# Depthwise convolutions of tiles 1 and 2 moved from VectorE to GpSimd, with the gathers of keys and values split around them

## Chip, cores and metric

The kernel runs on one core of one Trainium2 chip, as one launch. Its metric is the device time in microseconds, from the first to the last work of the launch; the median of several runs is given. The engines are TensorE (PE: matrix products; PEld is its weight load), VectorE (DVE), ScalarE (ACT), GpSimd (POOL) and SyncE (SP, which only issues DMAs). Each engine takes its own instructions in the order written; semaphores order the engines against each other.

## The reference

One step of a decoder layer serves 2048 tokens of a prompt and 64 tokens of eight samples with the same weights. What is computed, cut to the parts that the change touches:

```python
hn = rmsnorm(h, g_mix)
q, k, v, qi, ki, wi, glu = project(hn, pos, w_in, g_ik, b_ik)      # glu: 512 channels
a = attn_fn(q, qi, wi, k, v, ki)            # each query: index scores, top 256 keys, softmax over those
c, conv_state = causal_dwconv(glu, conv_prev, w_dw, b_dw)          # depthwise, 31 taps along the tokens
c = jax.nn.silu(layernorm(c, g_cln, b_cln))
h = h + jnp.concatenate([a, c], axis=-1) @ w_out
hn = rmsnorm(h, g_ffn)
u, ffn_state = causal_dwconv(hn @ w_up, ffn_prev, w_fc, b_fc)      # depthwise, 3 taps, 5632 channels
h = h + (jax.nn.silu(u[..., :D_FF]) * u[..., D_FF:]) @ w_down
gate = jax.nn.sigmoid(rmsnorm(h, g_ple) @ w_ple_gate)
h = h + (p @ w_ple) * gate                  # then the final rmsnorm gives y
```

The sample's keys, values and index keys of the past lie in pages of a cache (256 pages in use) and are found by a page table.

## The kernel before

**Tiles.** The prompt is cut into four tiles of 512 tokens, features on the partitions. Tile 3 is "wide": from its output projection on it carries the 64 sample tokens too. All data are float32. SBUF is one large "arena" in which buffers of different stages share places.

**Order of a tile's work.** For tile t: attention in four blocks of 128 queries (two halves of the heads each), output projection of t, then the input projection of tile t+1 (queries, keys, values, index queries and keys, and four pairs that give the GLU output of the convolution group), then the feed-forward of t: 12 pairs of up-projection column groups, half of the down projection, 10 more pairs, the other half, and the gate with the per-layer embedding. So the convolution input of tile t+1 is there before the feed-forward of tile t begins, and its result is needed late in the attention of tile t+1, when PE forms the mean over the channels (`conv_mean`, behind the seventh half block in tiles 1 and 2, at the start in tile 3).

**The index selection rides in the feed-forward.** The scores of the next tile's queries are formed ("index": PE products, ACT relu, DVE weighted sums, lines 2205 to 2210), the 256th largest score is found bit by bit in 32 tries (`find_bit`, lines 2167 to 2179), and a mask is written (`not_selected`). These steps are a queue, handed out by a planner (`make_plan`, lines 206 to 258): each place in the order (up, down, gate, value, ...) has room for so many nanoseconds of DVE, and the planner takes steps from the head of the queue while room is left. In tiles 1 and 2 the queue ends with 31 "tap" steps, each four DVE instructions of the depthwise convolution (`conv_tap`, line 2128: product with one tap's weight, added to the sum). Tile 1's taps come to lie in the feed-forward of tile 0, from its pair 20 to its gate; tile 2's lie in the gate of tile 1's feed-forward and in six value places of tile 2's own attention. Tile 0's taps are DVE's too, during its input projection.

**Tile 3's convolution is POOL's.** `conv` (lines 886 to 903) multiplies one tap into a buffer TERM (line 898) and adds it to the sum (line 901), 120 times, after 4 first multiplications. It runs under the feed-forward of tile 2.

**What DVE does in the feed-forward beside that.** For each column group: two taps of the 3-tap convolution (line 2441), for each pair the gated product (line 2457), for each output group of the down projection an addition to the residual (line 2412).

**POOL's order.** POOL issues most loads and stores and takes them strictly in order. After the sample's kept rows are stored (lines 934 and 935) it gathers the keys and values of the sample's 256 pages, key and value page in turn (`gather`, lines 869 to 878, one DMA of 64 KB each, eight pages to a turn of a loop). Then, for each tile: stores its keys and values, loads the next rope tables, waits for the tile's final norm, stores its output, and loads the residual input of the next tile into the same buffer H (line 986). The addition of the output projection (line 2412) waits for that load.

**Places.** The page table lies where TERM of tile 3 lies, so `conv` waits for the gathers (`kv_got`). The second half of the masked scores of tile 2 (`masks`, line 2302) is written over the same place, so DVE waits there for `kv_got` as well.

Of the kernel before, what the change touches and what calls it, by code (L numbers as in the profile page):

```python
# [18 lines left out]
DEC_B = 8  # L19
# [186 lines left out]
def make_plan(blocks):  # L206
# [8 lines left out]
    for g in range(N_TILES):  # L215
        mine = blocks[4 * g:4 * g + 4]
        queue = []
        if g == 0:
            queue += [("index", blk.b, u) for blk in mine if blk.selects for u in range(4 * blk.nch)]
        for blk in mine:  # L220
            if blk.selects:
                if g:
                    queue += [("index", blk.b, u) for u in range(4 * blk.nch)]
                queue += [("try", blk.b, k) for k in range(TRIES)]
                queue += [("select", blk.b, 0)]
        if g in (1, 2):
            queue += [("tap", mine[0].b, k) for k in range(CONV_W)]

        def cost(step):
            blk = blocks[step[1]]  # L230
            if step[0] == "tap":
                return 2980
            if step[0] == "index":
                return 2 * blk.widths[step[2] % blk.nch] + 340
            return blk.e + 680 if step[0] == "try" else 13 * blk.e // 2 + 1000

        left = 0
        for slot in slots(g, mine):
            more, units = room(slot, g, mine)
            left = min(left, 0) + more  # L240
            plan.setdefault(slot, [])
            while queue:
                step = queue[0]
                if slot[0] == "due":
                    if step[0] == "tap" or step[1] > slot[1]:
                        break
                elif slot[0] == "score" and step[0] == "tap":
                    break
                elif left <= 0 or not more or (step[0] == "index" and not units):
                    break  # L250
                left -= cost(step)
                units -= step[0] == "index"
                plan[slot].append(queue.pop(0))
        assert not queue
        for slot in slots(g, mine):
            if slot[0] in ("due", "score", "value"):
                assert all(step[0] != "index" for step in plan[slot])
# [22 lines left out]
def build(nc, a, out):  # L280
    ctx = ExitStack()
    with ctx:
# [83 lines left out]
        PLEIN = view(MORE + 2048, [2, TILE])  # L366
        CARS = view(MORE + 3072, [2 * FT, DEC_B * 2])
        CV = ROPE
        TERM = view(MORE + 3072, [TILE])
        H = view(MORE + 3072 + 2 * FT * 2 * DEC_B, [KT_D, TILE])  # L370
        PTAB = BIG[0:1, MORE + 3072:MORE + 3072 + DEC_B * N_PAGES].bitcast(I32)

# [476 lines left out]
        def _(pl):  # L849
# [35 lines left out]

            def conv(t):

                pl.wait_ge(kv_got, 16 * 2 * DEC_B * N_PAGES)
                pl.wait_ge(rope_done, 10 * (t.q + 1))
                pl.wait_ge(glu_done, 4 * (t.q + 1))  # L890
                for j in range(4):
                    pl.tensor_scalar(CV[:, j, :], t.glu(j)[:, 0, 0:TILE], DWW[:, j, 0:1], DWB[:, 0, j:j + 1],
                                     ALU.mult, ALU.add).then_inc(pool_step, 1)

                for u in range(4 * (CONV_W - 1)):
                    k, j = 1 + u // 4, u % 4
                    pl.wait_ge(pool_step, 4 + u)
                    pl.tensor_scalar(TERM, t.glu(j)[:, 0, k:k + TILE], DWW[:, j, k:k + 1], None, ALU.mult)\  # L898
                        .then_inc(pool_term, 1)
                    pl.wait_ge(pool_term, u + 1)  # L900
                    pl.tensor_tensor(CV[:, j, :], CV[:, j, :], TERM, ALU.add).then_inc(pool_step, 1)  # L901
                pl.wait_ge(pool_step, 4 * CONV_W)
                pl.sem_inc(conv_out, 4)

            def keys_out(t):
# [27 lines left out]
            pl.wait_ge(cs_full, 4 * (sample.c + 1))  # L933
            pl.dma_start(KEPT, KEEP_E[:, :]).then_inc(spilled, 16)
            pl.dma_start(KEPT_NF, NFs_E[:, :]).then_inc(spilled, 16)
            gather(("k", "v"), 0, DEC_B * N_PAGES, kv_got)
            for t in tiles:
                g = t.g
                if g:
                    keys_out(t)  # L940
                    if g == 2:

                        pl.wait_ge(t_full, t.mine[-1].turns)
                        pl.dma_start(PLEIN[:, :, :], a["p_t"][:, :, t.cols]).then_inc(ple_in, 16)
                    if not t.wide:
                        next_rope(t)
                if t.wide:

                    pl.wait_ge(glu_done, 4 * t.q + 4)
# [15 lines left out]
                    pl.wait_ge(so_full, 8)  # L965
                    pl.dma_start(PLEw[:, :, :], a["p_t"][:, :, t.fcols]).then_inc(ple_in, 16)

                if g == 2:
                    conv(tiles[3])
                if t.wide:  # L970
                    pl.wait_ge(up_in, 2 * FT * N_TILES)
                    pl.dma_start(out["ffn_p"], CAR[:, :, :]).then_inc(io_out, 16)
# [11 lines left out]
                if g + 2 < N_TILES:  # L984
                    nxt = tiles[g + 1]
                    pl.dma_start(H[:, :, :], a["x_t"][:, :, nxt.cols]).then_inc(xh_full, 16)
                    if g == 0:
                        pl.dma_start(PLEIN[:, :, :], a["p_t"][:, :, nxt.cols]).then_inc(ple_in, 16)
            pl.wait_ge(io_out, stored)
            pl.wait_ge(keys_stored, 48 * N_TILES)  # L990
            pl.wait_ge(cs_out, 112)
# [978 lines left out]
        def _(ve):  # L1970
# [288 lines left out]
            def selection(slot):  # L2259

                for what, b, u in plan.get(slot, []):
# [4 lines left out]
                        sample_select()  # L2266
                        continue
                    blk = blocks[b]
                    if what == "tap":
                        conv_taps(tiles[blk.g], u, u + 1)  # L2270
                        continue
                    S, e = SC[:, blk.at:blk.at + blk.e], blk.e
                    if what == "index":
                        if u == 0 and (blk.i == 0 or not blocks[b - 1].selects):
# [27 lines left out]
            def masks(units, i):  # L2302
# [9 lines left out]
                if i == 1 and blk.g == 2:  # L2312

                    ve.wait_ge(kv_got, 16 * 2 * DEC_B * N_PAGES)
                for j in (2 * jj, 2 * jj + 1):
                    if i == 1 and blk.g == 3 and j == 3:

# [339 lines left out]
```

## Time and profile before

| | us |
|---|---|
| median of 3 runs | 4252.46 |
| lowest and highest run | 4251.48, 4258.03 |
| span of the profiled execution, first to last instruction | 4247.4 |
| median less that span | 5.1 |
| PE busy in the profiled execution | 3950.2 |
| DVE busy | 2656.8 |
| ACT busy | 1086.0 |
| POOL busy | 802.8 |

The profile is of one execution, and of that execution only the span is on the page; the median of the runs stands 5.1 us above it. Busy times are unions over the span, so an engine's idle time in a window is the window less its busy time. A share of the whole span says little about one stage: the windows below are cut by the start of DVE's gated products (line 2457) and residual additions (line 2412). A row of the windows view has start and end, length, then the busy time of PE, PEld, DVE, ACT and POOL (number of instructions in brackets), the granted TensorE clock as a share of full speed, the DMA engines' busy share and GB/s. F0, F1 and F2 name the windows from the first to the last gated product of the feed-forward of tiles 0, 1 and 2; E0 and E1 the rest of the feed-forward of tiles 0 and 1; A2 the attention of tile 2. "Idle before, releaser" says how long an engine stood idle ahead of an instruction, and what ended it.

### The profile page before, as it was taken

The page shows a single profiled execution, that of the slowest core. Times are in us where ns is not written, and L with a number is a line of the kernel's source. Part 1 is how long each engine was busy: PE and PEld are TensorE (multiplying, and loading weights), DVE is VectorE, ACT ScalarE, POOL GpSimd, SP SyncE. Part 2 cuts the span into 40 slices and gives each one's busy share as a digit, 9 for nine tenths or more (in the row PEclk, how much of TensorE's full clock was granted, in tenths as well). Part 3 has the DMA queues.
Part 4 walks back from the last instruction along what each step waited for, and adds up shares of the span by engine and source line. Part 5 has one row for each costly group of instructions (what it writes and reads, how often), then busy time and mean ns, then how long its engine had stood idle before and what let it go on. Part 6 is the DMA issues. An engine that isn't in the chain of part 4 may idle for free.

```text
span 4247.4 us, 40412 instructions
## 1 busy us (share of the span) xinstructions
PE 3950.2 (93%) x13224; PEld 2023.6 (48%) x13224; DVE 2656.8 (63%) x4869; ACT 1086.0 (26%) x2166; POOL 802.8 (19%) x1089
## 2 busy tenths in 40 slices
PE   8978889999989999999989999999989889999997
PEld 3633344444444444444444444334334447777775
DVE  6785877889654368887785449999688421321213
ACT  1124102212144122122155122222125541220211
POOL 5440005555000000000000019996000000000000
PEclk9979999999999999999999999999999999999998
DMA  4352114445221111122110212121210093112121
GB/s 145 122 138 80 60 60 145 146 146 162 75 91 46 64 70 60 65 79 71 64 56 35 79 52 77 54 70 65 69 66 12 1 272 107 68 60 74 67 80 44
DMA packets 157636, 349.76 MB, mean 82 GB/s; under 512 B 21488, under 2 KB 103920, under 8 KB 135824
## 3 DMA queue, kind: packets, MB, share of 16 engines
q1 hardware_dynamic: 124112, 274.74, 19.3%
q0 software_dynamic: 33344, 72.68, 5.8%
q8 instruction: 105, 1.72, 0.2%
q14 instruction: 75, 0.61, 0.0%
HBM read 334.33 MB, written 55.16 MB: 92 GB/s over the span
## 4 chain that ended last, share of the span: by engine, by line
PE 78%; DVE 14%; ACT 4%; issue 2%; DMA 1%; SPq 0%; POOL 0%; DVEq 0%; ACTq 0%; POOLq 0%
PE ps L1041 34%; PE ps L1039 16%; PE ps L1054 12%; DVE t_t L2173 5%; PE ps L1218 3%; PE ps L1258 3%; PE ps L1269 3%; PE ps L1102 2%; DVE arena L2441 1%; DVE arena L2128 1%; PE ps L1405 1%; PE ps L1078 1%; DVE threshold_tried L2177 1%; ACT arena L1646 1%; PE ps L1062 1%
## 5 line engine op out<-in xcount | busy, mean ns | idle before, releaser
L1041 PE MATMUL ps<-arena,weight_ring 128*128 128x512 f32 x3936 | 1725.3, 599 | 34.9 <-DVE arena L2457 16.6
L1041 PEld LDWEIGHTS ps<-arena,weight_ring 128*128 128x128 f32 x3936 | 751.8, 192 | 997.8 <-issue 968.7
L2173 DVE TENSOR_SCALAR_CACHE_REDUCE t_t<-arena,threshold_tried 128x384 bf16<-128x384 f32 (+13 forms) x448 | 661.8, 1477 | 10.9
L1039 PE MATMUL ps<-arena,weight_ring 128*128 128x288 f32 x2592 | 637.2, 409 | 16.4 <-DVE arena L1985 11.1
L1039 PEld LDWEIGHTS ps<-arena,weight_ring 128*128 128x128 f32 x2592 | 495.5, 191 | 155.5 <-issue 12.7
L1054 PE MATMUL ps<-arena,weight_ring 128*128 128x512 f32 (+1 forms) x1360 | 520.3, 545 | 3.9 <-DVE arena L2063 3.5
L2441 DVE SCALAR_TENSOR_TENSOR arena<-arena,ffn_conv_w 128x512 f32<-128x512 f32 x352 | 281.9, 801 | 338.5 <-ACT ffn_carry L1906 244.7
L1054 PEld LDWEIGHTS ps<-arena,weight_ring 128*128 128x128 f32 x1360 | 251.8, 205 | 264.9 <-issue 259.7
L1890 ACT COPY arena<-ffn_carry 128x2 f32<-128x2 f32 x176 | 33.9, 192 | 1176.5 <-PE ps L1041 816.2
L2412 DVE TENSOR_TENSOR arena<-arena,ps 128x512 f32<-128x512 f32 (+1 forms) x96 | 67.3, 701 | 329.4 <-PE ps L1039 197.4
L981 POOL DMA_DIRECT2D out_y<-arena x3 | 2.7, 895 | 1321.1 <-DVE arena L1985 1152.4
L2128 DVE SCALAR_TENSOR_TENSOR arena<-glu,dw_w,arena 128x512 f32<-128x512 f32 x360 | 246.5, 745 | 2.0
L1258 PE MATMUL ps<-const_mats,arena 128*128 128x128 f32 x1088 | 177.3, 292 | 56.6 <-ACT arena L1757 51.1
L898 POOL TENSOR_SCALAR arena<-glu,dw_w 128x512 f32<-128x512 f32 x120 | 213.1, 1776 | 11.8
L1773 ACT COPY squares<-ps 128x512 f32<-128x512 f32 x272 | 155.2, 585 | 227.2 <-PE ps L1258 227.0
L1269 PE MATMUL ps<-squares,arena 128*64 128x256 f32 x1088 | 179.7, 409 | 19.8 <-ACT squares L1773 19.7
L1218 PE MATMUL ps<-arena 64*128 64x512 f32 (+3 forms) x640 | 168.4, 612 | 29.3 <-DVE neg_max L2296 28.5
L1102 PE MATMUL ps<-arena 64*128 64x512 f32 (+3 forms) x608 | 145.3, 588 | 53.1 <-ACT arena L1646 52.6
L1258 PEld LDWEIGHTS ps<-const_mats,arena 128*128 128x128 f32 x1088 | 118.3, 144 | 155.3 <-issue 86.7
L1590 ACT ACTIVATE squares<-arena 128x512 f32<-128x512 f32 (+1 forms) x131 | 75.7, 593 | 429.8 <-DVE arena L2412 270.1
L1646 ACT ACTIVATE arena<-ps 128x1024 f32<-128x1024 f32 (+3 forms) x152 | 135.0, 920 | 187.4 <-PE ps L1102 116.4
L901 POOL TENSOR_TENSOR arena<-arena 128x512 f32<-128x512 f32 x120 | 163.8, 1365 | 10.0
(229 smaller groups left out, 3653.4 us busy)
## 6 DMA issues: line engine op xcount, KB each, us to landing
weight_ring<-in_w_pairs SPq DMA_DIRECT2D x165, 1024.0 KB, 4.8
weight_ring<-in_w_down SPq DMA_DIRECT2D x64, 704.0 KB, 4.1
gathered_k<-in_k_t POOLq DMA_DIRECT2D x256, 64.0 KB, 2.1
gathered_v<-in_v_t POOLq DMA_DIRECT2D x256, 64.0 KB, 2.1
arena<-gathered_k SPq DMA_DIRECT2D x64, 256.0 KB, 5.5
arena<-gathered_v SPq DMA_DIRECT2D x64, 256.0 KB, 3.3
arena<-in_x_t SPq DMA_DIRECT2D x8, 1024.0 KB, 9.7
gathered_idx<-in_idx_t POOLq DMA_DIRECT2D x256, 32.0 KB, 2.0
```

Of the source, the lines that this page charges most:

```text
L898: pl.tensor_scalar(TERM, t.glu(j)[:, 0, k:k + TILE], DWW[:, j, k:k + 1], None, ALU.mult)\
L1039: ins = mm(bank[:, half, :], w, src[:, half, :], start=start, stop=stop)
L1041: ins = mm(bank, w, src, start=start, stop=stop)
L1054: ins = mm(bank[:, 0:t.n], w[:, m, k, :], src[:, k, 0:t.n], start=k == 0, stop=k == KT_D - 1)
L1102: ins = mm(PS[:, bank + m, 0:w], QI[r, hp, blk.rows], KIT[r, c * TILE:c * TILE + w], start=True, stop=True)
L1218: ins = mm(PS[:, bank + m, 0:w], Q[r, j, blk.rows], KT[r, c * TILE:c * TILE + w], start=True, stop=True)
L1258: ins = nc.tensor.transpose(PP[k % 2][:, (2 * kv + jl) * P:(2 * kv + jl + 1) * P], pr[:, kv, kc * P:(kc + 1) * P], mat["ident"])
L1269: ins = mm(PP[2 + jj][64 * kv:64 * kv + 64, 0:2 * P], V[:, kc, 64 * kv:64 * kv + 64], PT[:, (p0 + kc) % 2, kv * 2 * P:(kv + 1) * 2 * P], s ...
L1646: A.activation(R[:, g % 2, :, 0:w], PS[:, bank:bank + 2, 0:w], ACT.Relu).then_inc(l_read, 1)
L2128: W.scalar_tensor_tensor(out=xc, in0=w, scalar=DWW[:, j, k:k + 1], in1=xc, op0=ALU.mult, op1=ALU.add).then_inc(conv_step, 1)
L2173: step(W.tensor_scalar(junk, S, TRY[:, :].bitcast(F32), 0.0, ALU.is_ge, ALU.add, accum_out=COUNT[:, :]))
L2441: ins = W.scalar_tensor_tensor(out=tc[:, 0:TILE], in0=ub[:, k:k + TILE], scalar=FCW[:, col, k:k + 1], in1=tc[:, 0:TILE], op0=ALU.mult, op1 ...
```

## The change

The planner no longer hands out taps for tiles 1 and 2, and DVE no longer computes them. POOL's `conv` is now called for tiles 1, 2 and 3, each time in the pass of POOL's loop that belongs to the tile before, that is under that tile's feed-forward. Each call has its own buffer for the scaled tap and its own counts on the semaphores; the sum goes to the place where DVE had it for tiles 1 and 2.

POOL's order around it: in the pass of tile 0 it stores tile 1's keys and values, loads the rope tables of tile 2, convolves tile 1 and then gathers the key pages alone; it stores tile 0's output and loads tile 1's residual; then it gathers the value pages. In the pass of tile 1 it stores tile 2's keys and values and convolves tile 2. Tile 1's convolution waits for the stores of the kept rows (`spilled`) in place of the gathers; tile 2's waits for both gathers. DVE has one wait more: at the second half of tile 2's first masks, for the end of tile 2's convolution, as that convolution's buffer lies there.

```diff
--- before.py
+++ after.py
@@ -223,13 +223,9 @@
                     queue += [("index", blk.b, u) for u in range(4 * blk.nch)]
                 queue += [("try", blk.b, k) for k in range(TRIES)]
                 queue += [("select", blk.b, 0)]
-        if g in (1, 2):
-            queue += [("tap", mine[0].b, k) for k in range(CONV_W)]
 
         def cost(step):
             blk = blocks[step[1]]
-            if step[0] == "tap":
-                return 2980
             if step[0] == "index":
                 return 2 * blk.widths[step[2] % blk.nch] + 340
             return blk.e + 680 if step[0] == "try" else 13 * blk.e // 2 + 1000
@@ -242,10 +238,8 @@
             while queue:
                 step = queue[0]
                 if slot[0] == "due":
-                    if step[0] == "tap" or step[1] > slot[1]:
+                    if step[1] > slot[1]:
                         break
-                elif slot[0] == "score" and step[0] == "tap":
-                    break
                 elif left <= 0 or not more or (step[0] == "index" and not units):
                     break
                 left -= cost(step)
@@ -366,7 +360,7 @@
         PLEIN = view(MORE + 2048, [2, TILE])
         CARS = view(MORE + 3072, [2 * FT, DEC_B * 2])
         CV = ROPE
-        TERM = view(MORE + 3072, [TILE])
+        TERMS = {1: view(TILE * 3, [TILE]), 2: view(MORE + 3072, [TILE]), 3: view(MORE + 3072, [TILE])}
         H = view(MORE + 3072 + 2 * FT * 2 * DEC_B, [KT_D, TILE])
         PTAB = BIG[0:1, MORE + 3072:MORE + 3072 + DEC_B * N_PAGES].bitcast(I32)
 
@@ -885,21 +879,25 @@
 
             def conv(t):
 
-                pl.wait_ge(kv_got, 16 * 2 * DEC_B * N_PAGES)
+                term, s0, t0 = TERMS[t.g], 4 * CONV_W * (t.g - 1), 4 * (CONV_W - 1) * (t.g - 1)
+                if t.g == 1:
+                    pl.wait_ge(spilled, 32)
+                else:
+                    pl.wait_ge(kv_got, 16 * 2 * DEC_B * N_PAGES)
                 pl.wait_ge(rope_done, 10 * (t.q + 1))
                 pl.wait_ge(glu_done, 4 * (t.q + 1))
                 for j in range(4):
-                    pl.tensor_scalar(CV[:, j, :], t.glu(j)[:, 0, 0:TILE], DWW[:, j, 0:1], DWB[:, 0, j:j + 1],
+                    pl.tensor_scalar(t.conv_sum(j), t.glu(j)[:, 0, 0:TILE], DWW[:, j, 0:1], DWB[:, 0, j:j + 1],
                                      ALU.mult, ALU.add).then_inc(pool_step, 1)
 
                 for u in range(4 * (CONV_W - 1)):
                     k, j = 1 + u // 4, u % 4
-                    pl.wait_ge(pool_step, 4 + u)
-                    pl.tensor_scalar(TERM, t.glu(j)[:, 0, k:k + TILE], DWW[:, j, k:k + 1], None, ALU.mult)\
+                    pl.wait_ge(pool_step, s0 + 4 + u)
+                    pl.tensor_scalar(term, t.glu(j)[:, 0, k:k + TILE], DWW[:, j, k:k + 1], None, ALU.mult)\
                         .then_inc(pool_term, 1)
-                    pl.wait_ge(pool_term, u + 1)
-                    pl.tensor_tensor(CV[:, j, :], CV[:, j, :], TERM, ALU.add).then_inc(pool_step, 1)
-                pl.wait_ge(pool_step, 4 * CONV_W)
+                    pl.wait_ge(pool_term, t0 + u + 1)
+                    pl.tensor_tensor(t.conv_sum(j), t.conv_sum(j), term, ALU.add).then_inc(pool_step, 1)
+                pl.wait_ge(pool_step, s0 + 4 * CONV_W)
                 pl.sem_inc(conv_out, 4)
 
             def keys_out(t):
@@ -933,17 +931,25 @@
             pl.wait_ge(cs_full, 4 * (sample.c + 1))
             pl.dma_start(KEPT, KEEP_E[:, :]).then_inc(spilled, 16)
             pl.dma_start(KEPT_NF, NFs_E[:, :]).then_inc(spilled, 16)
-            gather(("k", "v"), 0, DEC_B * N_PAGES, kv_got)
             for t in tiles:
                 g = t.g
-                if g:
+                if t.wide:
                     keys_out(t)
+                elif g:
                     if g == 2:
 
                         pl.wait_ge(t_full, t.mine[-1].turns)
                         pl.dma_start(PLEIN[:, :, :], a["p_t"][:, :, t.cols]).then_inc(ple_in, 16)
-                    if not t.wide:
                         next_rope(t)
+                if not t.wide:
+                    after = tiles[g + 1]
+                    if not after.wide:
+                        keys_out(after)
+                    if g == 0:
+                        next_rope(after)
+                    conv(after)
+                    if g == 0:
+                        gather(("k",), 0, DEC_B * N_PAGES, kv_got)
                 if t.wide:
 
                     pl.wait_ge(glu_done, 4 * t.q + 4)
@@ -965,8 +971,6 @@
                     pl.wait_ge(so_full, 8)
                     pl.dma_start(PLEw[:, :, :], a["p_t"][:, :, t.fcols]).then_inc(ple_in, 16)
 
-                if g == 2:
-                    conv(tiles[3])
                 if t.wide:
                     pl.wait_ge(up_in, 2 * FT * N_TILES)
                     pl.dma_start(out["ffn_p"], CAR[:, :, :]).then_inc(io_out, 16)
@@ -986,6 +990,7 @@
                     pl.dma_start(H[:, :, :], a["x_t"][:, :, nxt.cols]).then_inc(xh_full, 16)
                     if g == 0:
                         pl.dma_start(PLEIN[:, :, :], a["p_t"][:, :, nxt.cols]).then_inc(ple_in, 16)
+                        gather(("v",), 0, DEC_B * N_PAGES, kv_got)
             pl.wait_ge(io_out, stored)
             pl.wait_ge(keys_stored, 48 * N_TILES)
             pl.wait_ge(cs_out, 112)
@@ -2266,9 +2271,6 @@
                         sample_select()
                         continue
                     blk = blocks[b]
-                    if what == "tap":
-                        conv_taps(tiles[blk.g], u, u + 1)
-                        continue
                     S, e = SC[:, blk.at:blk.at + blk.e], blk.e
                     if what == "index":
                         if u == 0 and (blk.i == 0 or not blocks[b - 1].selects):
@@ -2312,6 +2314,7 @@
                 if i == 1 and blk.g == 2:
 
                     ve.wait_ge(kv_got, 16 * 2 * DEC_B * N_PAGES)
+                    ve.wait_ge(conv_out, 4 * (blk.g + 1))
                 for j in (2 * jj, 2 * jj + 1):
                     if i == 1 and blk.g == 3 and j == 3:
```

## Rows read from the trace of the kernel before

**Rows 1.** The page: span, busy time by engine (part 1), chain by engine (part 4).
```profile
span 4247.4 us, 40412 instructions
...
PE 3950.2 (93%) x13224; PEld 2023.6 (48%) x13224; DVE 2656.8 (63%) x4869; ACT 1086.0 (26%) x2166; POOL 802.8 (19%) x1089
...
PE 78%; DVE 14%; ACT 4%; issue 2%; DMA 1%; SPq 0%; POOL 0%; DVEq 0%; ACTq 0%; POOLq 0%
```

**Rows 2.** Windows in the order F0, F1, F2, E0, E1, A2 (columns above).
```profile
654.00:1055.00 401.00, 392.12 (x952) 170.10 (x952) 340.84 (x733) 93.31 (x217) 235.06 (x481) 0.99 0.47 147
1565.00:1973.00 408.00, 396.32 (x984) 170.03 (x982) 343.12 (x593) 102.75 (x225) 0.00 (x0) 1.00 0.19 67
2550.00:2971.00 421.00, 395.84 (x968) 170.39 (x966) 401.03 (x517) 98.80 (x221) 364.79 (x232) 0.98 0.19 65
1055.00:1213.00 158.00, 151.25 (x344) 66.21 (x346) 104.61 (x154) 17.48 (x26) 7.44 (x16) 0.97 0.23 77
1973.00:2131.00 158.00, 151.63 (x342) 66.39 (x344) 119.38 (x184) 17.48 (x26) 0.00 (x0) 0.96 0.20 69
2131.00:2312.00 181.00, 157.56 (x940) 74.73 (x936) 128.27 (x303) 100.08 (x162) 4.06 (x6) 0.96 0.09 32
```

**Rows 3.** DVE groups by line and shape, 1547 to 1950 (count, busy us, mean ns, idle).
```profile
L2441 DVE SCALAR_TENSOR_TENSOR arena<-arena,ffn_conv_w 128x512 f32<-128x512 f32 x80 | 59.9, 749 | 37.7 <-ACT ffn_carry L1908 36.2
...
L2210 DVE SCALAR_TENSOR_TENSOR arena<-arena,idx_head_w 128x512 f32<-128x512 f32 x28 | 21.0, 752 | 1.0
...
L2208 DVE SCALAR_TENSOR_TENSOR arena<-arena,idx_head_w 128x512 f32<-128x512 f32 x21 | 15.7, 747 | 2.2 <-ACT arena L1646 2.2
...
L2457 DVE TENSOR_TENSOR arena<-arena 128x512 f32<-128x512 f32 x20 | 13.8, 692 | 1.1 <-ACT arena L1911 0.5
...
L2412 DVE TENSOR_TENSOR arena<-arena,ps 128x512 f32<-128x512 f32 x8 | 5.5, 688 | 14.8 <-PE ps L1041 14.8
```

**Rows 4.** The same, 2540 to 2930, with tile 3's convolution on POOL.
```profile
L2441 DVE SCALAR_TENSOR_TENSOR arena<-arena,ffn_conv_w 128x512 f32<-128x512 f32 x76 | 75.0, 989 | 12.6 <-ACT ffn_carry L1908 11.2
...
L2210 DVE SCALAR_TENSOR_TENSOR arena<-arena,idx_head_w 128x512 f32<-128x512 f32 x24 | 27.5, 1145 | 0.8
...
L2208 DVE SCALAR_TENSOR_TENSOR arena<-arena,idx_head_w 128x512 f32<-128x512 f32 x18 | 21.4, 1190 | 0.0
...
L2457 DVE TENSOR_TENSOR arena<-arena 128x512 f32<-128x512 f32 x18 | 21.1, 1172 | 0.6
...
L2412 DVE TENSOR_TENSOR arena<-arena,ps 128x512 f32<-128x512 f32 x8 | 5.4, 679 | 0.3 <-PE ps L1041 0.3
```

**Rows 5.** POOL groups by line, 2530 to 2940.
```profile
L898 POOL TENSOR_SCALAR arena<-glu,dw_w 128x512 f32<-128x512 f32 x120 | 213.1, 1776 | 11.8
L901 POOL TENSOR_TENSOR arena<-arena 128x512 f32<-128x512 f32 x120 | 163.8, 1365 | 10.0
```

**Rows 6.** Line 877: duration min/median/max, first and last start of the gathers.
```profile
L877 POOL DMA_DIRECT2D gathered_idx<-in_idx_t x256: 486/486/598, 22.5 to 286.1; - x128
...
L877 POOL DMA_DIRECT2D gathered_v<-in_v_t x256: 486/486/756, 642.5 to 1064.0; - x128
```

**Rows 7.** A2: PE's waits for masking (total, times, longest); line 2128; timeline.
```profile
PE ps L1218 <- DVE neg_max L2296: 8.2, 5, 3.5
...
L2128 DVE SCALAR_TENSOR_TENSOR arena<-glu,dw_w,arena x80: 739/743/749, 2131.9 to 2265.1; 128x512 f32<-128x512 f32 x80
...
2131.92 2.73 DVE L2128 SCALAR_TENSOR_TENSOR arena<-glu,dw_w,arena 128x512 f32<-128x512 f32 x4
```

**Rows 8.** Timeline (start, length) of line 935, 986, 2412; landing of line 986's load.
```profile
638.66 0.55 POOL L935 DMA_DIRECT2D kept_selection<-arena  x1
...
1241.01 0.91 POOL L986 DMA_DIRECT2D arena<-in_x_t  x1 [6.91 <-DMA out_y<-arena]
...
1352.12 0.68 DVE L2412 TENSOR_TENSOR arena<-arena,ps 128x512 f32<-128x512 f32 x1
...
arena<-in_x_t POOLq DMA_DIRECT2D x1, 2048.0 KB, 10.1
```

## The prediction

> **What bounds the kernel now.** I read the page first. TensorE (PE) is busy 93% of the span and carries 78% of the chain that ended last, VectorE (DVE) 14% [rows 1]. So a change on DVE or GpSimd (POOL) counts only where PE stands idle for it, and I went from the page to windows of the stages concerned. F0, F1, F2 are the stretches from the first to the last gated product (line 2457) of the feed-forward of tiles 0, 1, 2; E0 and E1 the rest of it in tiles 0 and 1 (second half of the down projection, gate); A2 is tile 2's attention.
>
> PE's idle time in each is the window less PE's busy time [rows 2]: F0 401.0 - 392.1 = 8.9 us, F1 408.0 - 396.3 = 11.7, F2 421.0 - 395.8 = 25.2, E0 158.0 - 151.3 = 6.7, E1 158.0 - 151.6 = 6.4, A2 181.0 - 157.6 = 23.4. The reader is to see one thing above all: F1 and F2 give PE the same work (396.3 and 395.8 us), but F2 is 13 us longer, and F2 is the one stretch of the three in which POOL computes (364.8 us busy), because tile 3's depthwise convolution already runs there. DVE is 85% busy in F0, 84% in F1 and 95% in F2. The change turns F0 and F1 into stretches like F2.
>
> **What the convolution on POOL does to DVE.** The groups of DVE by line in F1 [rows 3] and F2 [rows 4] show what grows: the two-input operations on SBUF. Line 2441 goes from 749 to 989 ns, 2457 from 692 to 1172, 2210 from 752 to 1145, 2208 from 747 to 1190. Line 2412, which has one input in PSUM, stays at 688 and 679. In F2 that is 76 x 0.240 + 18 x 0.480 + 24 x 0.393 + 18 x 0.443 = 18.2 + 8.6 + 9.4 + 8.0 = 44 us of DVE for the full-width operations, beside which PE idles 25.2 - 11.7 = 13.5 us more: 0.31 us of PE per us of DVE.
> The Trainium skill, "SBUF — State Buffer", section "Who interferes with whom", says that a DVE instruction with two SBUF inputs contends with a GpSimd instruction that reads SBUF, and that the later of the two blocks fully rather than shares. Which lines grow and which don't agrees with it. If every such DVE operation met a running POOL operation by that rule, the sum would be another one; that is the third rival below.
>
> **The change, part by part.**
> *Taken from DVE.* 31 taps x 4 channel groups for each of two tiles, 248 instructions of about 0.743 us [rows 7], 184 us in all. Where do they lie? The plan is a queue with the taps last, so all index, threshold and selection steps keep their slots. Tile 1's taps fill E0 and the last slots of F0; tile 2's fill E1 and A2. In E0 and E1 PE idles 6.7 and 6.4 us with 100 and 44 taps of the plan beside it: PE is hardly kept by them, and I take 0 there (bounds: 0, and the 6.4 to 6.7 us of each). In A2 80 taps take 59.5 us of DVE, but PE waits for the masking behind them only 8.2 us over five waits [rows 7]; four taps of 2.73 us stand directly ahead of the first mask of A2. I take a gain of 7 us: the 8.2 less one wait of under a microsecond that no tap precedes. Bounds: 0, and all 23.4 us of PE's idle time in A2. Late next in A2 are ScalarE's exponentials and copies of the transposed probabilities, which it waits for already.
>
> *Added to POOL.* One convolution is 120 multiplications and 120 additions, 213.1 + 163.8 us busy with 21.8 us of gaps [rows 5], and four first multiplications of under 1.8 us: about 402 us. Tile 1's can start when the kept rows have been stored: issue at 638.7 [rows 8], and POOL issues tile 1's stores and a rope load meanwhile, so about 645 (655 at most, if that store takes the residual's 10 us); it ends about 1047 and covers nearly all of F0. Its cost is DVE's growth in F0. By the code F0 has 88 operations of line 2441, 22 of 2457, 20 full-width ones of 2210 and 15 of 2208: 88 x 0.240 + 22 x 0.480 + 20 x 0.393 + 15 x 0.443 = 21.1 + 10.6 + 7.9 + 6.6 = 46 us of DVE, by 0.31 some 14 us of PE. The last slots of F0 lose 20 taps (15 us of DVE) and can catch up a little: I take 12. Tile 2's covers F1 from about 1589 on (below): 80 x 0.240 + 20 x 0.480 + 28 x 0.393 + 21 x 0.443 = 49 us of DVE by the counts of [rows 3], by 0.31 15 us of PE. Bounds for both: 0, if DVE's idle time (60 us in F0, 65 in F1) took it all; 46 and 49, if PE waited for every microsecond. I take 12 and 15 because F2 is the nearest row there is: same work on PE, same plan, same convolution.
>
> *Moved: the gathers.* Before, keys and values go together, 512 transfers in turn from 642 to 1064 [rows 6]. They are bound by POOL's issuing: 256 index pages, eight to a turn as in the split version, took 264 us. So the keys run from 1047 to about 1311, in E0, the attention of tile 1 and a bit of its output projection. Then POOL, which takes its work in order, stores tile 0's output (0.9 us of issue, some 7 to land) and loads tile 1's residual: issue at about 1319 instead of 1241.0, landing 10.1 us later [rows 8], at 1329. The first addition to that residual ran at 1352.1 [rows 8] and moves to 1364 with F0's 12 us. Cover: 23 to 35 us; cost 0, and microsecond for microsecond if the cover is gone. The values then run from about 1321 to 1585, so tile 2's convolution starts at about 1589, 24 us into F1's window, and ends about 1991, in E1. What waits for it is the second half of A2's masks (the added wait; the rest of A2's masks is queued behind it on DVE) and the channel mean late in A2; A2 begins at 2131 before any shift, 140 us later. Cost 0, and if that cover were gone, microsecond for microsecond. DMA: in F0 the gathers double the traffic (147 against 67 GB/s [rows 2]) while PE idles less than in F1, so gathers beside weight loads cost nothing there, and I cost them at nothing under the projections of tiles 1 and 2.
>
> *Order of stores.* Tile 1's and 2's keys and values are stored earlier, the rope rows of tile 2 are loaded earlier; nothing waits for the stores, and the loads have hundreds of microseconds. Cost 0.
>
> **Sum.** +12 (F0) + 15 (F1) - 7 (A2) + 0 = +20 us. The profiled span is 4247.4; the median of the runs, 4252.46, is 5.1 above it, which I keep as what lies around the span: 4267.4 in the profile, 4272.5 in the median. No change that this kernel's runs can tell is within 0.2%, 8.5 us.
>
> **Rivals.**
> 1. *DVE's slack swallows it; faster.* Place: F0 and F1. DVE is idle 60 and 65 us there, more than the 46 and 49 that are added, and PE may run two column pairs ahead. Where each slot's growth is less than the slot's idle time, PE loses nothing, and A2 decides: from a gain of 8.5 us there the kernel is faster, and at 14 us, twice my value and within the 23.4, it takes 4238. Against it: F2 would have had slack too, 65 us by F1's measure, and PE idled 13.5 us more. Between this and the forecast lies no change: F0 and F1 cost up to 15 us together.
> 2. *The residual comes late.* If convolution and key gather together need over 35 us more than 666 (POOL is held up by DVE as well, and its longest waits are in no row of F0), tile 1's additions wait, then its output projection. At 60 us more: +25 on top of the forecast, 4297. For it: POOL's order is strict, and two long steps now stand ahead of that load. Against: the cover.
> 3. *Every two-input operation is blocked.* POOL would be busy 380 of 402 us, 94%; half of its mean operation (1.57 us) is 0.79, so 0.74 us for each of the 145 operations counted in F0 and 149 in F1: 107 and 110 us of DVE. Less 60 and 65 us of slack, some 92 us on the path: 4338 with A2's gain. This is what the full block of the page "SBUF — State Buffer" (Trainium skill, section "Who interferes with whom") would come to if each met one. Against it: line 2441's mean grew by 0.24 and not 0.74.
>
> **Chances and range.** Forecast 0.62 (own range 4262 to 4286), rival 1 0.13, no change between them 0.12, rival 2 0.08, rival 3 and anything larger 0.05. Range for 8 in 10: 4248 to 4296, which leaves out most of rival 1 and all of rival 3. Faster 0.13, same 0.12, slower 0.75.
>
> **What the profile after would show.** Line 2128 loses 240 instructions; lines 892, 898 and 901 triple. In F0 and F1 line 2441 is near 0.98 us and 2457 near 1.1; PE's idle time there is near 21 and 27 us; if it stays at 9 and 12, rival 1 holds. A2 shrinks by about 7 us, and PE's waits for masking there almost vanish. The residual of tile 1 lands before its first addition; a DVE wait for that load says rival 2. No wait for the convolution's end appears in A2. I am wrong in kind if F0 and F1 don't grow, or if something beside them and A2 moves by over 5 us.

## The result, and the profile after

The changed kernel takes 4307.44 us (median of 4 runs, 4302.42 to 4308.76) against 4251.97 for the kernel before in the same runs: ratio 1.0125, interval 1.0111 to 1.0140, that is 1.25% slower. The forecast had the sign, and the places, but 4272.5 for the time and 4296 for the top of the range. The profiled execution took 4302.42 us, 1.5 us above its span.

The page after, as [rows 1]: span, busy time by engine, chain by engine.
```profile
span 4300.9 us, 41551 instructions
...
PE 3970.6 (92%) x13224; PEld 2032.5 (47%) x13224; DVE 2624.6 (61%) x4621; ACT 1088.2 (25%) x2166; POOL 1553.6 (36%) x1577
...
PE 64%; DVE 28%; ACT 4%; issue 3%; DMA 2%; SPq 0%; POOL 0%; DVEq 0%; ACTq 0%; POOLq 0%
```
PE has the same 13224 matmuls, and DVE is busy 32 us less in all, yet DVE's share of the chain doubles from 14% to 28%. Where that happens is to be seen in the windows after, cut and ordered as [rows 2] (columns: stretch, length, busy PE, PEld, DVE, ACT, POOL, granted clock, DMA share, GB/s); the last one ends at the first output addition of tile 2.
```profile
659.00:1079.00 420.00, 396.40 (x952) 171.37 (x952) 389.06 (x718) 94.01 (x217) 377.69 (x271) 0.97 0.21 70
1588.00:2029.00 441.00, 404.13 (x984) 172.79 (x982) 412.05 (x592) 103.40 (x225) 384.33 (x254) 0.97 0.19 65
2600.00:3023.00 423.00, 397.15 (x967) 170.79 (x965) 400.32 (x515) 98.81 (x221) 363.44 (x232) 0.97 0.19 65
1079.00:1236.00 157.00, 150.64 (x342) 66.04 (x344) 33.10 (x45) 17.47 (x26) 72.25 (x149) 0.97 0.43 132
2029.00:2188.00 159.00, 152.30 (x342) 66.66 (x344) 91.88 (x141) 17.48 (x26) 0.00 (x0) 0.96 0.20 68
2188.00:2383.00 195.00, 177.35 (x989) 83.60 (x986) 86.14 (x234) 112.44 (x179) 3.29 (x4) 0.97 0.13 46
```
F0 grew from 401 to 420 us, F1 from 408 to 441; E0 and E1 kept their length although DVE lost 72 and 27 us of work there. Tile 2's attention up to that addition took 203 us before and takes 195, and PE's waits for masking in it fell from 8.2 [rows 7] to 2.0 us; the row before and the waits after:
```profile
2131.00:2334.00 203.00, 179.29 (x990) 84.17 (x987) 138.54 (x315) 112.95 (x180) 5.10 (x7) 0.97 0.13 47
...
PE ps L1223 <- DVE neg_max L2298: 2.0, 2, 1.1
```
These three, +19, +33 and -7.5, give 45 of the 53.5 us between the spans; the rest lies ahead of F0 (+4.7 to the first gated product), in F2 (+2.6) and between F2 and the first addition behind tile 3's attention (+2.6), where nothing was changed. Runs below with the same code in those places differ by as much, so I don't explain it.

DVE groups in F1 after, 1588 to 2029, as [rows 3] (line, shapes, count, busy us, mean ns, idle before them), and behind them the taps in F1 before, 1565 to 1973:
```profile
L2444 DVE SCALAR_TENSOR_TENSOR arena<-arena,ffn_conv_w 128x512 f32<-128x512 f32 x84 | 87.8, 1047 | 8.4 <-ACT ffn_carry L1913 6.9
L2178 DVE TENSOR_SCALAR_CACHE_REDUCE t_t<-arena,threshold_tried 128x1408 bf16<-128x1408 f32 x32 | 53.6, 1676 | 0.7
...
L2215 DVE SCALAR_TENSOR_TENSOR arena<-arena,idx_head_w 128x512 f32<-128x512 f32 x28 | 33.3, 1189 | 1.0
...
L2213 DVE SCALAR_TENSOR_TENSOR arena<-arena,idx_head_w 128x512 f32<-128x512 f32 x21 | 25.4, 1211 | 1.4 <-ACT arena L1651 1.4
L2460 DVE TENSOR_TENSOR arena<-arena 128x512 f32<-128x512 f32 x21 | 18.6, 888 | 1.2 <-ACT arena L1916 0.5
...
L2210 DVE TENSOR_SCALAR arena<-arena,idx_head_w 128x512 f32<-128x512 f32 x7 | 6.9, 989 | 0.0
L2415 DVE TENSOR_TENSOR arena<-arena,ps 128x512 f32<-128x512 f32 x8 | 5.4, 682 | 7.6 <-PE ps L1046 7.6
...
L2441 DVE SCALAR_TENSOR_TENSOR arena<-arena,ffn_conv_w 128x512 f32<-128x512 f32 x84 | 62.9, 749 | 34.9 <-ACT ffn_carry L1908 33.3
```
The lines of [rows 3] (numbers now 2444, 2215, 2213, 2460) are about as slow as those of [rows 4], the gated products less (888 ns against 1172); line 2415, with one input in PSUM, kept its 0.68 us. The idle time ahead of the taps of the 3-tap convolution fell from 34.9 to 8.4 us: DVE waits much less for others than before.

PE's waits in F1 after (for whom, us in total, times, longest):
```profile
PE ps L1107 <- ACT arena L1651: 33.5, 12, 9.3
```
This is all of PE's waiting there (8.0 us in F1 before), and it stands ahead of one thing: the index products. Their bank is freed by a ReLU on ACT (line 1651) into two buffers, which DVE's weighting (line 2215) frees. DVE does its work in one order, written by the planner, so when it is late with anything PE notices at the next index product.

POOL after: the keys' gather (first and last start) and the load of the residual (two loads; the first is tile 1's).
```profile
L871 POOL DMA_DIRECT2D gathered_k<-in_k_t x256: 486/486/638, 1044.0 to 1307.7; - x128
...
L990 POOL DMA_DIRECT2D arena<-in_x_t x2: 899/914/928, 1321.4 to 2215.6; - x2
```
Forecast were 1047 to 1311 and 1319. The load landed within 9.7 us, 44 us ahead of the first addition (1375.4), and DVE waited for neither the residual nor the convolution.

### The profile page after: what moved, and what is told of

The parts are those of the page before. It is cut to its first block, busy times and chain, and to the rows that moved or that the text cites. A ratio compares the mean times of both kernels' runs of the same rounds, so it can differ in the third digit from the quotient of the medians.

```text
span 4300.9 us, 41551 instructions
## 1 busy us (share of the span) xinstructions
PE 3970.6 (92%) x13224; PEld 2032.5 (47%) x13224; DVE 2624.6 (61%) x4621; ACT 1088.2 (25%) x2166; POOL 1553.6 (36%) x1577
## 4 chain that ended last, share of the span: by engine, by line
PE 64%; DVE 28%; ACT 4%; issue 3%; DMA 2%; SPq 0%; POOL 0%; DVEq 0%; ACTq 0%; POOLq 0%
PE ps L1046 21%; PE ps L1044 15%; PE ps L1059 12%; DVE t_t L2178 10%; DVE arena L2444 4%; PE ps L1223 3%; PE ps L1263 3%; PE ps L1274 3%; DVE threshold_tried L2182 2%; PE ps L1107 2%; DVE bit_dropped L2180 1%; DVE arena L2460 1%; PE ps L1083 1%; PE ps L1410 1%; DVE arena L2235 1%
## 5 line engine op out<-in xcount | busy, mean ns | idle before, releaser
L896 POOL TENSOR_SCALAR arena<-glu,dw_w 128x512 f32<-128x512 f32 x360 | 632.6, 1757 | 35.4
L2444 DVE SCALAR_TENSOR_TENSOR arena<-arena,ffn_conv_w 128x512 f32<-128x512 f32 x352 | 330.1, 939 | 296.7 <-ACT ffn_carry L1911 244.2
L899 POOL TENSOR_TENSOR arena<-arena 128x512 f32<-128x512 f32 x360 | 488.3, 1356 | 30.1
L871 POOL DMA_DIRECT2D gathered_idx<-in_idx_t x256 | 125.0, 488 | 145.9 <-issue 145.3
```

The lines of the kernel that those rows point to most:

```text
L896: pl.tensor_scalar(term, t.glu(j)[:, 0, k:k + TILE], DWW[:, j, k:k + 1], None, ALU.mult)\
L899: pl.tensor_tensor(t.conv_sum(j), t.conv_sum(j), term, ALU.add).then_inc(pool_step, 1)
L2444: ins = W.scalar_tensor_tensor(out=tc[:, 0:TILE], in0=ub[:, k:k + TILE], scalar=FCW[:, col, k:k + 1], in1=tc[:, 0:TILE], op0=ALU.mult, op1 ...
```

## The experiments

Theory after the result: POOL's reading slows DVE, and a late DVE holds PE at the index products. Rivals: gathers, orders or POOL's writes cost something themselves; or every microsecond of DVE growth costs PE a fixed share, wherever it falls. Lengths of F0 and F1 below are from gated product to gated product; the rows are cut to whole microseconds. The edits are cut to the lines that matter.

**e1, only the first tap of tiles 1 and 2 on POOL** (the other 30 taps left out):
```diff
+taps = CONV_W if t.wide else 1
-for u in range(4 * (CONV_W - 1)):
+for u in range(4 * (taps - 1)):
```


> The changed kernel with 30 of the 31 taps of tiles 1 and 2 left out on POOL (their convolution is incomplete); order of stores, loads and gathers as in the change. Theory A (what the change costs is the convolution running on POOL beside DVE's two-input operations; PE then waits for DVE, and its granted clock falls for short stretches after such waits): F0 near 400 us and F1 near 408, as before the change, A2 still 7 us shorter, median 4242 to 4248. Theory B (one convolution costs the 13.5 us by which F2 exceeded F1, and the rest of the 55 us comes from what else moved, the gathers and POOL's order above all): F0 and F1 together still some 25 us longer than before, median near 4270.


Measured: 4248.18 us, ratio to before 0.9987 (0.9977 to 0.9996); F0 401.3, F1 408.1, tile 2's attention -7.7. Everything else of the change, the split gathers and the moved stores and loads among it, costs nothing; the loss is the convolution on POOL alone. F0 and F1 of e1 and PE's waits in its F1:
```profile
659.00:1060.00 401.00, 392.06 (x952) 170.04 (x952) 331.04 (x718) 93.08 (x217) 122.21 (x250) 0.99 0.34 110
1571.00:1979.00 408.00, 396.34 (x984) 170.03 (x982) 343.14 (x593) 102.90 (x225) 0.00 (x0) 1.00 0.19 67
...
PE ps L1108 <- ACT arena L1652: 8.0, 13, 1.1
```

**e2, 700 memsets on POOL for each of the two convolutions** (which are left out but for the first tap):
```diff
+for u in range(0 if t.wide else MEMSETS):
+    pl.wait_ge(pool_term, t0 + u)
+    pl.memset(term, 0.0).then_inc(pool_term, 1)
```


> As the run with one tap, but POOL fills the time of each convolution of tiles 1 and 2 with 700 memsets of 128x512, some 0.5 us each, which write SBUF and read nothing (the convolution is incomplete). Theory A with reads as the cause: DVE's lines 2444 and 2460 stay at 0.75 and 0.69 us, and the median is that of the run with one tap within 5 us. If POOL's writes hold DVE up too: those lines near 0.95 and 1.1 us, median 4290 to 4310.


Measured: 4249.97 us, ratio 0.9995 (0.9986 to 1.0005). F0 and F1 of e2 (columns as above):
```profile
658.00:1060.00 402.00, 392.07 (x952) 170.06 (x952) 333.41 (x718) 93.84 (x218) 362.64 (x686) 0.99 0.20 69
1571.00:1979.00 408.00, 396.10 (x983) 169.90 (x981) 345.99 (x593) 102.94 (x225) 351.34 (x661) 1.00 0.22 75
```
POOL is nearly as busy as with the convolution, and DVE grows by 2 to 3 us in place of 58 and 69 (against 331.0 and 343.1 in e1). So neither POOL's being busy nor its writing slows DVE; reading SBUF is what the convolution does beside that. A memset is also shorter (0.5 us) and computes nothing, and no run parts these from the reading. The Trainium skill names the reading: by "SBUF — State Buffer", section "Who interferes with whom", a DVE instruction with two SBUF inputs contends with a GpSimd instruction that reads SBUF, not with one that only writes it.

**e3, the kernel before with only the first tap of tile 3's convolution on POOL**:
```diff
-for u in range(4 * (CONV_W - 1)):
+for u in range(0):
```


> The kernel before with 30 of 31 taps of tile 3 left out on POOL (its convolution is incomplete). It gives F2 without a convolution beside it. Theory A: comparing F2 with F1 hid part of the price, since F2 has fewer index products for PE and lost clock; F2 falls from 421 to 390-398, median 4222 to 4231. Theory B: F2 falls by the 13.5 us of the prediction, to 407 or 408, median near 4239.


Measured: 4236.9 us, ratio 0.9959 (0.9945 to 0.9973). F2 of e3:
```profile
2553.00:2956.00 403.00, 391.44 (x968) 169.06 (x966) 342.87 (x516) 98.51 (x221) 0.00 (x0) 1.00 0.20 68
```
So tile 3's convolution cost F2 18 us, not the 13.5 that I had read from F2 less F1, and it added 58 us to DVE, not 44. F2 fell between the two theories (390 to 398, and 407 or 408).

**e4, the kernel before, tile 3's convolution begun ten column pairs later**:
```diff
 if g == 2:
+    pl.wait_ge(up_act, FT * 2 + 10)
     conv(tiles[3])
```


> The kernel before with tile 3's convolution started later, when ten of the 22 column pairs of F2 are done; it then runs in the second part of F2 and in E2, where PE hardly waits for DVE. Theory A: the first part of F2 loses its growth, some 8 to 12 us, E2 does not grow; median 4240 to 4245. Theory B makes the same sign but less: the 13.5 us are spread over the 402 us of the convolution, 177 us of which now lie in E2: 6 us, median 4246.


Measured: 4256.53 us, ratio 1.0005 (0.9996 to 1.0015): nothing gained, and both theories missed. F2 and the rest of that feed-forward in e4:
```profile
2555.00:2972.00 417.00, 394.25 (x967) 169.86 (x965) 380.49 (x516) 98.91 (x221) 265.69 (x173) 0.98 0.19 66
2972.00:3156.00 184.00, 171.82 (x408) 72.15 (x410) 140.63 (x170) 32.88 (x42) 114.65 (x72) 0.95 0.20 65
```
F2 is 3.4 us shorter and the rest 8 us longer (184 against 176): the cost went along with the convolution. Against e3's F2 it is still 14 us, although DVE grew by 38 there and not by 58.

**e5 and e6, the whole change with the planner re-priced** for the selections of tiles 1 and 2:
```diff
-return 4700, 4                                     # room of an up slot
+return (4400 if g in (1, 2) else 4700), 4          # e5; 4200 in e6
-return 2 * blk.widths[step[2] % blk.nch] + 340     # cost of an index unit
+return (3 if g in (1, 2) else 2) * blk.widths[step[2] % blk.nch] + 340    # e6 only
```


> The whole change, with the planner's room of an up slot cut from 4700 to 4400 ns for the selections of tiles 1 and 2, so that some 13 us of single-input threshold trials leave each of F0 and F1 for the slots that the taps have left. Theory (the DVE falls behind the slots' budget, and PE meets that backlog at the index products): some 0.3 to 0.5 us of PE per us of DVE moved, so F0 420 to about 415, F1 441 to about 434, PE idle before index products 21 to 17 and 33 to 28, time about 4293. Rival (the cost is the contended operations themselves, wherever the trials stand): the same operations are contended, F0 420, F1 441, time 4307.

> The whole change, with room 4200 ns and an index unit priced at 3 ns an element in place of 2 (both for the selections of tiles 1 and 2 alone): some 25 to 35 us of DVE work leave each of F0 and F1. Theory: F0 to about 407, F1 to about 418, PE idle before index products to about 10 and 15, the half-clock time in F1 from 31 to about 10 us, time about 4268, with E0 and E1 unchanged since their taps are gone. Rival: F0 420, F1 441, time 4307.


Measured: e5 4289.22 us, ratio 1.0083 (1.0070 to 1.0097), F0 423.0 (missed: no gain), F1 425.6. F0 and F1 of e5:
```profile
658.00:1081.00 423.00, 398.88 (x952) 172.58 (x952) 392.06 (x718) 93.86 (x217) 379.97 (x275) 0.96 0.20 71
1592.00:2018.00 426.00, 403.33 (x985) 171.69 (x983) 402.80 (x569) 103.56 (x226) 382.73 (x247) 0.98 0.19 67
```
In F0 the smaller room only changed the order: DVE has the same 718 instructions there as in the changed kernel. From F1 it moved 23 of 592. e6 4261.47 us, ratio 1.0018 (1.0009 to 1.0027), F0 403.5, F1 398.7 (some 9 us of this are nine index units that moved into E1). The rival that the contended operations cost the same wherever the trials stand, which had 4307 for both, falls. What e6 didn't foresee: tile 2's last selection ended so late in the gate slots that its attention took 210 us.

**e7, the change for tile 1 alone**, tile 2's taps back on DVE in their old slots:
```diff
+if after.g != 2:
     conv(after)
```


> The change for tile 1 alone: tile 2's convolution is back on DVE in its old slots, tile 3's stays where it was. If the two tiles' costs are separate: F0 +19 as in the changed kernel, F1 408 and the attention of tile 2 as before, time 4252 + 19 = 4271. If a part of F1's +33 is inherited from the late start of tile 1's stage, F1 stays above 412 and the time above 4276.


Measured: 4274.34 us, ratio 1.0052 (1.0038 to 1.0065); F0 422.3, F1 408.1. The two tiles' costs are separate: F1 has none of its 33 us when tile 1 alone is moved.

**e8, DVE slowed without POOL**: as e1, with two-input operations on constants added to DVE after the taps of the 3-tap convolution:
```diff
+if t.g in (0, 1) and f < 18 + 4 * t.g:
+    for x in range(3):
+        step(W.scalar_tensor_tensor(out=T12[:, 0, 0:256], in0=CM[:, 0:256], scalar=FCW[:, col, 1:2],
+                                    in1=CM[:, 0:256], op0=ALU.mult, op1=ALU.add))
```


> The changed kernel with only the first tap of tiles 1 and 2 on GpSimd (the other taps left out), and in their place 108 (F0) and 132 (F1) two-input DVE operations of 128x256 on constants, some 0.5 us each with their waits: DVE grows by about 55 to 60 us in F0 and 65 to 72 in F1 without any GpSimd work. Theory (DVE's lost time is the whole path): F0 401 to about 418, F1 408 to about 435, idle before index products near 20 and 30, time about 4248 + 44 = 4292. Rival (GpSimd's reads also slow ACT or PE, or the growth must fall on the index units themselves): F0 and F1 grow by under half of that, time under 4270.


Measured: 4324.92 us, ratio 1.0168 (1.0154 to 1.0182). F0 and F1 of e8:
```profile
655.00:1080.00 425.00, 396.76 (x952) 171.43 (x952) 380.58 (x823) 94.10 (x217) 121.42 (x250) 0.96 0.32 104
1591.00:2050.00 459.00, 404.88 (x984) 172.94 (x982) 402.94 (x718) 104.00 (x225) 0.00 (x0) 0.95 0.17 60
```
With no convolution on POOL, 50 and 60 us more on DVE alone cost 24 and 51 us, more than in the changed kernel, and again ahead of the index products (39.6 us in F1). DVE's lost time is enough to explain the loss. It costs more than expected (4292), while DVE itself still idles 44 and 56 us. The place of the added work may be why, as it is tied to each slot, ahead of the index units; no run shows that.

**e9, e6 with more room in the down projection's second half**, so that tile 2's last selection ends earlier:
```diff
-(7500 if slot[2] else 8200, 6)
+((9500 if g in (1, 2) else 7500) if slot[2] else 8200, 6)
```


> The whole change with the prices of e6 (room 4200 ns, index unit 3 ns an element, tiles 1 and 2) and 9500 in place of 7500 ns of room in a slot of the second half of the down projection, so that tile 2's last selection ends three gate slots earlier. Theory: F0 about 403 and F1 about 399 as in e6, E1 about 9 us longer (nine index units stand there), and the attention of tile 2 at 195 us to its first output add (as in the changed kernel) in place of 210: time 4261 - 14 = about 4247, some 6 us under the kernel before. Rival (the attention of tile 2 is late for another reason than DVE's selection): about 4261.


Measured: 4247.01 us, ratio 0.9988 (0.9979 to 0.9997): this version is 0.12% faster than the kernel before, less than the 0.2% that I had set as the bound of what can be told, though its interval lies below 1. F0, F1, E1 and tile 2's attention in e9:
```profile
655.00:1057.00 402.00, 393.28 (x956) 169.86 (x956) 371.13 (x676) 93.55 (x217) 370.88 (x252) 0.99 0.21 71
1567.00:1963.00 396.00, 388.83 (x949) 168.12 (x947) 365.56 (x537) 94.23 (x217) 362.56 (x250) 1.00 0.22 76
...
1963.00:2133.00 170.00, 161.46 (x380) 69.25 (x382) 136.08 (x204) 26.25 (x35) 32.12 (x22) 0.96 0.19 65
2133.00:2328.00 195.00, 177.63 (x989) 83.89 (x987) 86.41 (x235) 112.91 (x180) 3.29 (x4) 0.97 0.13 45
```
F1 is 12 us shorter than before and E1 12 us longer, mostly because nine index units changed places; what is gained is the 8 us of tile 2's attention.

**e10, the changed kernel with the index unit's price alone; e11 and e12, the kernel before with the same prices** (e11 the index price, e12 all of e9's), no convolution moved. The edits are those of e5, e6 and e9.


> The whole change with the index unit's price alone raised from 2 to 3 ns an element (tiles 1 and 2), room and all else as in the change. If it is the bunching of index units, four in a slot, that makes PE wait: F0 under 410, F1 under 420, time about 4270. If it is the whole load of DVE in the slots: as with the room alone, F0 about 420, F1 about 428, time about 4290.

> The kernel before with the same one price raised (index unit 3 ns an element for tiles 1 and 2), no convolution moved. Idle before index products is only 6 and 8 us there, so by the theory little is to be had: F0 and F1 each up to 5 us shorter, the attention of tile 2 some 3 us longer with more taps in it, time 4246 to 4254.

> The kernel before with all the prices of e9, no convolution moved. F0 about 396, F1 about 395, E1 9 us longer, and the attentions of tiles 1 and 2 longer, since taps pushed out of the gate slots land there (8 more in tile 2, 2 in tile 1, some 3 us of DVE each): time 4252 to 4265. If it is as fast as e9, what e9 gains comes from the prices and not from the move.


Measured: e10 4300.65 us (1.0113, 1.0097 to 1.0128), F0 430.4, F1 427.8: spreading the index units alone does not stop PE's waits, and in F0 the new order of the same steps is 10 us worse at the same DVE time. F0 and F1 of e10:
```profile
655.00:1085.00 430.00, 399.62 (x952) 172.16 (x952) 388.51 (x717) 93.80 (x217) 381.44 (x281) 0.97 0.21 71
1596.00:2024.00 428.00, 404.52 (x983) 172.49 (x981) 389.91 (x561) 103.50 (x225) 373.44 (x240) 0.97 0.18 64
```
e11 4269.46 us (1.0036, 1.0022 to 1.0049) and e12 4267.15 us (1.0034, 1.0021 to 1.0048): the prices alone make the kernel before slower, above the forecasts. F0, F1 and tile 2's attention in e12:
```profile
656.00:1057.00 401.00, 393.34 (x956) 170.04 (x956) 310.13 (x676) 93.91 (x219) 235.13 (x480) 0.99 0.47 147
1569.00:1960.00 391.00, 387.06 (x949) 167.57 (x947) 310.98 (x538) 93.56 (x217) 0.00 (x0) 1.00 0.20 71
...
2128.00:2350.00 222.00, 183.56 (x986) 86.38 (x983) 165.40 (x357) 112.77 (x180) 5.11 (x7) 0.92 0.12 41
```
Under equal prices (e9 against e12) the move adds 61 and 55 us to DVE in F0 and F1 and costs 2 and 5 us there, and it takes 27 us from tile 2's attention. These prices were set for the moved convolutions; the best prices for the kernel before were not sought.

## Why the prediction was wrong

Right were these steps: which operations slow down, and nearly by how much (the four lines of F1 grew by 51 us against the 49 counted: 25 taps, 22 index weightings, 4 products); that F0 and F1 pay; the 7 us of tile 2's attention, by the very waits that were named; nothing for E0, E1, the gathers, the residual and the added wait. Rivals 2 and 3 had no part in it.

The step that failed is the price, "by 0.31 some 14 us of PE" and "by 0.31 15 us of PE": a mean price, taken from F2 and applied as a proportion, to a growth that was counted too small. It gave 12 and 15 us; F0 and F1 cost 19 and 33, which is 25 of the 33 us by which the span missed. Two parts can be told apart:

- The growth. It was counted over four lines only. These grew by 42 us in F0, where the trace has 84, 22, 18 and 14 operations of them and not 88, 22, 20 and 15, and by 51 in F1. Narrower index units, line 2210 and the steps of the selection add 16 and 18 us, so that DVE grew by 58 and 69 us (after less e1) in place of 46 and 49. At 0.31 that makes 18 and 21 us: enough for F0, 12 short for F1. For the 2 us taken off in F0 because taps leave it the runs show nothing: in e1 DVE is 10 us less busy there than before, and F0 is as long (401.3 against 401.4).
- The price. F1 paid 33 us for 69, which is 0.48. With other orders of DVE's work the shares are others again: 2 for 61 and 5 for 55 (e9 against e12), 24 for 50 and 51 for 60 (e8 against e1). So there is no one price of a microsecond of DVE. That 0.31 holds for F2 is luck: both its terms were too small, 13.5 for 18 us and 44 for 58 (e3), and the quotient stayed the same.

What the runs show in its place is a bound and not yet a price (F1 of e6 and e9 is left out, as it has less work for PE):

| stretch | length | DVE busy | DVE idle |
|---|---|---|---|
| F0 e1 / e9 / after / e5 / e10 / e8 | 401 / 402 / 420 / 423 / 430 / 425 | 331 / 371 / 389 / 392 / 389 / 381 | 70 / 31 / 31 / 31 / 41 / 44 |
| F1 e1 / after / e5 / e10 / e8 | 408 / 441 / 426 / 428 / 459 | 343 / 412 / 403 / 390 / 403 | 65 / 29 / 23 / 38 / 56 |
| F2 e3 / e4 / before | 403 / 417 / 421 | 343 / 380 / 401 | 60 / 37 / 20 |

In none of these rows does DVE idle less than 20 us. Growth can be nearly free above that (F0 in e9: 40 us of DVE for 1 us), as rival 1 had it; from e9 to the changed kernel 18 us more of DVE make F0 18 us longer. But the idle time left does not give the length: after, e5 and e10 do the same steps of DVE in F0 in three orders, with the same busy time within 4 us, and take 420, 423 and 430 us; e4 and e8 cost 14 to 51 us with 37 to 56 us of idle time left. So the order of the steps decides as well. What the cost of a given order is, and why F1 paid 0.48, stays open.

The rows ahead of the prediction had a warning: DVE still idled 20 us in F2 [rows 2] while PE idled 25 us, so the "60 us in F0, 65 in F1" of rival 1 could not all be slack. It would not have sufficed: with 20 us left idle and the full growth, the bound gives 8 us in F0 (58 less 70 - 20) and 24 in F1 (69 less 65 - 20).

That F1 and F2 "give PE the same work" was wrong too: F1 has 36 index units against 32 in F2 (144 and 128 matmuls of that line in the trace). PE was busy 396 us in both only because F2 ran at a mean granted clock of 0.98 (part of it at 1.2 GHz, the lower of the two levels, after PE had waited) and F1 at 1.00, which is 2.4 GHz. Without tile 3's convolution F2 keeps PE busy for 391.4 us (e3).

The clock's part in F1 is not separated: 25 of the 33 us are idle time of PE, and 8 are longer busy time, with the granted clock at 0.97 on the mean after 1.00. Whether PE would otherwise have waited for DVE in these 8 us, no run shows.

## What to carry to other kernels

When work moves beside an engine that it slows, count that engine's whole growth in the stretch (all lines, by busy time with and without, not only the large ones). Don't carry a price per microsecond from one stretch to another: here it lay between 0.03 and 0.85, by how much idle time the slowed engine had and in which order it did its work. Idle time is slack only in part: DVE kept 20 us of it or more wherever PE waited, and growth less that slack was a lower bound for the cost, not the cost. And an order written by a planner holds the old durations: the move lost 1.25% with the old prices, and with new ones it came out 0.12% under the kernel before, less than the 0.2% that was set as the bound of what can be told, while the same prices without the move lost 0.34%.

## What was not expected of the hardware

- Not only two-input operations grew: line 2210 has one input of 512 columns in SBUF and a scalar column, writes float32, and went from 482 ns (e1, F1) to 989. Line 2178, one input in SBUF with an accumulated result, stayed at 1676 ns (1677 in e1) beside a POOL that was busy 87% of F1. The Trainium skill, "SBUF — State Buffer", section "Who interferes with whom", draws the line there: `tensor_scalar` can, when its operands allow it, run in a mode that takes the port pair shared with GpSimd; the form that also writes out its accumulator can't. These two numbers agree.

The two lines in F1 of e1, where they have the numbers 2211 and 2179:
```profile
L2179 DVE TENSOR_SCALAR_CACHE_REDUCE t_t<-arena,threshold_tried 128x1408 bf16<-128x1408 f32 x32 | 53.7, 1677 | 0.7
...
L2211 DVE TENSOR_SCALAR arena<-arena,idx_head_w 128x512 f32<-128x512 f32 x7 | 3.4, 482 | 1.4 <-ACT arena L1652 1.4
```

- In F1 the mean growth of an operation was a fraction of a POOL operation: taps 749 to 1047 ns (the longest 1857), index weightings 752 to 1189, gated products 692 to 888, beside POOL operations of 1.35 to 1.78 us.
- Some of POOL's operations took longer too: of the 360 multiplications in the changed kernel half took at most 1.564 us, but the mean is 1.757 and the longest 5.013.
